# Sixteen cache copies behind every fourth weight load of up and down, instead of behind each of the first sixteen of up

### Which function is being tuned?

```python
x = x + rmsnorm(merge_out(o_a, o_b, o_c, w_out), g_mix_post)     # attention and convolution
h = rmsnorm(x, g_mlp_pre)
a = relu(h @ w_up)                                               # w_up 1024 x 4096
x = x + rmsnorm((a * a) @ w_down, g_mlp_post)                    # w_down 4096 x 1024
new_a_k_sample = concatenate([cache_a_k, ak], axis=1)[:, -2048:] # 384 floats a row, the same for a_v
new_b_k_sample = concatenate([cache_b_k, bk], axis=1)[:, -128:]  # 128 floats a row, the same for b_v
```

### What does the change do?

Which loads the copies stand behind.

Before, the loads of up 0 to 15 were each followed by one piece. Now the 64 loads of up and down are counted through, and each fourth (the loads 3, 7, ... 63) is followed by a piece: a_k behind up, a_v behind down. The small copy of b_v goes from behind up 31 to behind up 28, that of b_k stays behind up 30. The pieces, their order and their size remain.

```diff
     CACHE_PIECES = 8
+    CACHE_STRIDE = 2 * FB // (2 * CACHE_PIECES)
...
             for unit in STREAM[AT["out", 4]:]:
                 load(unit)
-                if unit[0] == "up" and unit[1] < 2 * CACHE_PIECES:
-                    copy_cache("a_k" if unit[1] < CACHE_PIECES else "a_v", AW, CACHE_PIECES, unit[1] % CACHE_PIECES)
-                if unit[0] == "up" and unit[1] in (FB - 2, FB - 1):
+                ff = unit[1] + (FB if unit[0] == "down" else 0)
+                if unit[0] != "out" and ff % CACHE_STRIDE == CACHE_STRIDE - 1:
+                    piece = ff // CACHE_STRIDE
+                    copy_cache("a_k" if piece < CACHE_PIECES else "a_v", AW, CACHE_PIECES, piece % CACHE_PIECES)
+                if unit[0] == "up" and unit[1] in (FB - 2, FB - 4):
                     copy_cache("b_k" if unit[1] == FB - 2 else "b_v", KVW, 1, 0)
```

### Where does the old version spend its time?

How to read it: one execution, slowest core, us unless ns; L and a number is a source line. 1 busy time by engine, 2 the same in 40 slices (tenths; PEclk the granted TensorE clock), 3 DMA queues, 4 the chain that set the end, 5 groups by cost and what they waited for, 6 DMA issues and landing times.

```text
span 504.3 us, 9184 instructions; the slowest of 8 cores (500.1 to 504.3 us)
## 1 busy us (share of the span) xinstructions
PE 489.0 (97%) x3623; PEld 454.8 (90%) x3623; DVE 282.5 (56%) x552; ACT 231.7 (46%) x429; POOL 112.4 (22%) x180
## 2 busy tenths in 40 slices
PE   9999999999999999999999999998999999999992
PEld 9999999877899978685899989998999999999992
DVE  3779622892356567363776577543655544544534
ACT  5557302540144357342685456744756634334321
POOL 0011078112132135212310210422443310000000
PEclk9999999999999999999989999999999999999997
DMA  6787520740032517241314895999756555555602
GB/s 175 216 245 245 150 78 2 148 122 11 13 90 60 188 28 180 71 133 31 63 71 147 247 226 155 264 233 251 273 171 184 200 170 174 199 171 181 197 2 86
DMA packets 28428, 73.73 MB, mean 146 GB/s; under 512 B 11021, under 2 KB 13663, under 8 KB 27696
## 3 DMA queue, kind: packets, MB, share of 16 engines
q1 hardware_dynamic: 26640, 70.99, 48.6%
q0 software_dynamic: 1744, 2.15, 1.9%
HBM read 70.63 MB, written 8.68 MB: 157 GB/s over the span
## 4 chain that ended last, share of the span: by engine, by line
PE 87%; DMA 5%; DVE 3%; ACT 2%; issue 1%; DVEq 0%; POOL 0%; ACTq 0%; POOLq 0%
PE bank L824 23%; PE bank L825 22%; PE bank L826 22%; DMA raw<-in_w 5%; PE bank L947 3%; PE squares L1087 2%; PE squares L1095 2%; PE bank L1024 2%; PE bank L1059 2%; PE squares L1079 1%; PE bank L999 1%; PE bank L1035 1%; ACT w_hi L1242 1%; DVE w_lo L1487 1%; PE bank L1065 1%
## 5 line engine op out<-in xcount | busy, mean ns | idle before, releaser
L1487 DVE TENSOR_TENSOR w_lo<-raw,w_hi 128x1024 fp32r<-128x1024 f32 x85 | 103.9, 1224 | 81.2 <-ACT w_hi L1242 81.1
L1242 ACT CAST w_hi<-raw 128x1024 fp32r<-128x1024 f32 x85 | 88.7, 1046 | 89.9 <-PE bank L826 67.5
L824 PE MATMUL bank<-m_hi,w_hi 128*128 128x264 f32 x320 | 92.1, 288 | 3.3 <-DVE w_lo L1487 2.6
L825 PE MATMUL bank<-m_lo,w_hi 128*128 128x264 f32 x320 | 90.7, 283 | 0.0
L826 PE MATMUL bank<-m_hi,w_lo 128*128 128x264 f32 x320 | 90.6, 283 | 0.0
L824 PE MATMUL bank<-a_hi,w_hi 128*128 128x264 f32 x256 | 72.6, 284 | 0.0
L825 PE MATMUL bank<-a_lo,w_hi 128*128 128x264 f32 x256 | 72.5, 283 | 0.0
L826 PE MATMUL bank<-a_hi,w_lo 128*128 128x264 f32 x256 | 72.5, 283 | 0.0
L824 PEld LDWEIGHTS bank<-m_hi,w_hi 128*128 128x128 f32 x320 | 60.3, 188 | 5.0 <-issue 4.2
L825 PEld LDWEIGHTS bank<-m_lo,w_hi 128*128 128x128 f32 x320 | 60.3, 188 | 0.0
L826 PEld LDWEIGHTS bank<-m_hi,w_lo 128*128 128x128 f32 x320 | 60.0, 188 | 0.0
(11 more groups left out here) (237 smaller groups left out, 999.4 us busy)
## 6 DMA issues: line engine op xcount, KB each, us to landing
raw<-in_w SPq DMA_DIRECT2D x92, 512.0 KB, 4.2
out_o_a_k_s<-in_cache_a_k SPq DMA_DIRECT2D x8, 382.5 KB, 10.3
out_o_a_v_s<-in_cache_a_v SPq DMA_DIRECT2D x8, 382.5 KB, 13.7
bias_raw<-bias_source SPq DMA_DIRECT2D x24, 96.0 KB, 4.8
raw<-in_dec_k SPq DMA_DIRECT2D x1, 1920.0 KB
dec_v<-in_dec_v SPq DMA_DIRECT2D x1, 1920.0 KB, 10.6
bias_raw<-bias_source SPq DMA_DIRECT2D x12, 104.0 KB, 6.6
x<-in_xq SPq DMA_DIRECT2D x1, 1056.0 KB, 6.4
```

Source lines behind the costliest of these rows:

```text
L824: pe.matmul(out, w[0], x[0], start=first, stop=False)
L825: pe.matmul(out, w[0], x[1], start=False, stop=False)
L1242: last = nc.scalar.copy(half(w_hi, unit), raw_of(unit))
L1487: last = nc.vector.tensor_tensor(half(w_lo, unit), raw_of(unit), f32(half(w_hi, unit)), ALU.subtract)
```

### What were the times without the change?

| what | before |
|---|---|
| time, median of 3 runs | 506.32 us |
| the profiled execution: its time, and the span of its slowest core (core 0) | 506.14 us, 504.3 us |
| spans of the other cores | 500.1 to 503.2 us |
| granted TensorE clock, core 0 | 0.990 |
| busy: TensorE, VectorE, ScalarE, GpSimd | 489.0, 282.5, 231.7, 112.4 us |
| loads raw<-in_w | 92, 512.0 KB each, 4.2 us from issue to landing (median) |
| copies of a_k, of a_v | 8 and 8, 382.5 KB each, 10.3 and 13.7 us to landing (median) |
| share of the chain that ended last: TensorE, DMA | 87%, 5% (all of it raw<-in_w) |

### Faster or slower?

Change in run time: -0.93%.

The changed kernel takes 502.2 us against 506.82 us of the kernel before, both medians of six runs (the kernel before was run three more times): a ratio of 0.9907 with a 95% interval of 0.9894 to 0.992, that is 4.7 us less (506.82 x 0.0093), between 4.1 and 5.4. The profiled execution took 502.13 us, its slowest core (core 5) 500.3 us; the other cores took 498.4 to 500.2.

What follows compares the result with a forecast made beforehand. TensorE was taken to set the time in up and down while weights arrive. Removing its whole stall, read as 2.57 to 3.6 us, with nothing replacing it, gave 503.2 us, 3.1 less; range 501.9 to 505.0.

Steps and rivals of the forecast that it cites:

- That the stall goes whole and nothing takes its place: Up and down stages: TensorE's stall vanishes entirely, as copies moved into down fill idle DMA time.
- A pair of load and copy takes 3.8 us where a load is wanted every 2.8: First 16 up loads before the change: full DMA engines take 3.8 us per pair, TensorE wants a load every 2.8.
- Sixteen pairs fall behind by about 16 us, and four buffers hide most of it: Up stage before the change: lag of about 16 us, mostly hidden by four load buffers, which run dry at the end.
- A gain of 3.1 us: Whole kernel: 503.2 us, 3.1 us less; TensorE's stall read as 2.57 us idle or 3.6 us by its instructions.
- The DMA share of 0.77: Up and down after the change: four loads and a copy need 8.6 us of DMA work in 11.2 us.
- room behind the last copy: End of down: the last copy is done some 14 us before the span ends, so outputs aren't delayed.
- The feared way to a slower kernel: Down stage: each of eight copies makes TensorE wait about 0.4 us, ending near 507.9 us; chance of slower 0.04.
- 2.2 us for 382.5 KB where a load of 512 KB costs 1.6: DMA engines, up and down: cost per copy, a pair less its load, against cost per load, of all sixteen engines.

### Why was the prediction right in its cause and short in its size?

**The main cause.** Before the change the last nine of the sixteen copies stood behind nine loads in a row. A load and a copy together took 3.8 us on the DMA engines and TensorE 2.9 us over a unit of weights, so the four load buffers and the split buffers ran dry, and TensorE waited: 1.5 to 4.2 us on the cores, between the norm after out and the norm after down. With a copy behind every fourth load this stretch takes 180.6 to 180.7 us on every core, against 182.2 to 184.9. With only those nine copies kept dense and the other seven spread, the time was that of the kernel before (ratio 0.9999, 0.9966 to 1.0031), though other pieces of the caches stood behind the nine loads and the small copy of b_v behind the same load as after the change.

**That the stall goes whole and nothing takes its place: right.** TensorE has no wait for a split unit left on any core, and with the sixteen copies left out altogether the kernel takes 502.06 us, no less than the 502.2 of the change beyond the uncertainty.

**A pair of load and copy takes 3.8 us where a load is wanted every 2.8: about right for that stall, low for longer runs.** In the stall of the kernel before, ScalarE's roundings that waited for loads started 3.84 us apart (from 325.40 to 352.31 us, seven steps); TensorE takes a unit each 2.9 us (loads of the changed kernel go out four in 11.6 us). In sixteen dense pairs in down the loads went out 4.24 us apart (402.57 to 440.77 us on core 7, nine steps).

**Sixteen pairs fall behind by about 16 us, and four buffers hide most of it: wrong.** The loads pause for 13 us after the seventh copy, since the units behind wait for the norm, and the lag of the first seven is worked off there. Unbroken runs tell the true sizes: sixteen dense copies lost 10.0 to 12.1 us in down and 10.4 to 11.5 us in up, eight dense copies in down 1.3 to 2.6. From the middles of the two runs in down, 11.0 and 1.9, a pair falls behind by (11.0 - 1.9)/8 = 1.1 us, and the buffers hide 8 x 1.1 - 1.9 = 7 us, an estimate; nine pairs then lose 9 x 1.1 - 7 = 3 us, which lies within the 1.5 to 4.2 of the kernel before and just under the 3.1 to 5.3 of the kernel with only the nine dense. The forecast had two errors here that nearly cancelled: too many pairs in the run, and too much hidden. They did no harm to the forecast time by luck of method: its 3.1 us were read from TensorE's stretches and not worked out from the lag.

**A gain of 3.1 us: the mis-sized term.** It lay between two readings of the stretch from 335 to 365 us on core 0: TensorE's idle time, 2.57 us, and its missing matmuls, 30 at 0.119 us, 3.6 us. Only the second was near. Between the norm after out and the norm after down core 0 lost 3.9 us, and of the two profiled spans' difference of 4.0 us that is nearly all; the timed difference is 4.7 (4.1 to 5.4). The idle column is low, as a matmul is listed with 0.28 us while the next one starts 0.12 us after it: at each wait the last matmul's tail of 0.16 us counts as busy although nothing new starts. Over the five waits of core 0 that is 0.8 us, an estimate, of the 1.0 us between the two readings. The column of the weight loads, 12.96 and 13.56 of 15 us in the same two halves, would have given 2.04 + 1.44 = 3.48 us, near the missing matmuls. The Trainium skill, "Perfetto Trace Analysis", section "Identifying the Most-Contended Engine", says that the busy share of matmuls is no good measure of how near the peak a kernel is, as they are pipelined. The trace agrees: the stretch that counted 13.50 of 15 us busy started 108 matmuls, where a full one starts 126. The other 0.7 us of the 4.7 is that the profiled execution of the kernel before, at 506.14 us, was that much faster than its median of 506.82; whether its stall was shorter than in the others, no trace shows.

**The DMA share of 0.77, a little high, and room behind the last copy: right.** The changed kernel shows 0.66 to 0.76 in the stretches read. The last copy goes out at 472.7 us and copies land in about 6 us, some 21 us before the end of the span at 500.3; the forecast had allowed 14.

**The feared way to a slower kernel, 0.4 us of waiting behind each copy in down: didn't happen.** Loads issued after the first copy went out, at 289 us, typically land within 4.1 to 5.0 us by core, against 3.3 to 4.7 with no copies, and within 8.6 us at the worst; ScalarE waited for none of them on any core. Its one wait of 0.4 us on core 5 came at 278 us, ahead of the copies.

**Moving the copies out of up was not what helped.** With all sixteen in up behind every second load, the DMA engines 0.88 to 0.94 busy, the kernel took 502.05 us.

### What carries over to other kernels?

Traffic that nobody reads was free here wherever it and the loads fitted into the time that the consumer takes over those loads: a copy behind every fourth or every second load cost nothing, with the DMA engines busy up to 0.94. A burst that doesn't fit cost only what the buffers didn't hide: 1.3 to 2.6 us for eight in a row, 10 to 12 for sixteen. So spread such traffic by counting DMA time per unit of compute, and let it run below full engines rather than in a burst. Before multiplying a lag by the number of transfers, look in the queue's timeline for pauses: the one of 13 us here reset it, and what counted was the longest unbroken run. Size a stall of TensorE by the matmuls that are missing from the stretch, by the idle time of its weight loads, or between two marks that both kernels pass, and not by the idle time of its matmuls.

The Trainium skill, "Perfetto Trace Analysis", section "Optimization Strategy", says that a gap which keeps repeating on the engine that should be full can mean too few buffers. Here the gaps came four times in a row, up to 1.5 us each on core 5 before the change, and thinner traffic closed them; more buffers were not tried.

### What did the runs show of the hardware that was not expected?

A copy from HBM to HBM weighed more on the DMA engines than its bytes say. With loads alone they moved 183 GB/s at a share of 0.56 (core 0 of the kernel before, 365 to 480 us), which would be 327 GB/s if they were full, an estimate; with a copy behind each load they were full (0.93 to 1.04) at 221 to 243 GB/s. The forecast had priced that in, with 2.2 us for 382.5 KB where a load of 512 KB costs 1.6. It had not expected that the dense stretch is not steady: loads behind copies arrived 3.84 us apart on core 0 of the kernel before, and went out 4.24 us apart on core 7 in the unbroken run of sixteen in down, and 4.12 us apart on core 2 in that in up (344.82 to 381.94 us, nine steps), though the loads and copies are of the same size. Why was not followed up.
